# One inference step of a hybrid layer: sample states decoded early, key pages in other ring slots, head norms taken one by one

## The edit

The states' slots go from 10 and 11 to 2 and 3, and the key and value pages use slots 10 and 11 in place of 2 and 3, so that four of the six page slots wait for no block of w_in. Block 4 of w_in takes slots 2 and 3. The last block of w_in is cut in halves and mixed with the prompt's FoX attention. The sample's state steps go from the end of the list to just ahead of the prompt's HGRN2 heads; ScalarE does the decay and VectorE one fused multiply-add per head, in place of three VectorE operations per token. The HGRN2 heads are normed one by one. The split of the experts' bias goes from POOL to ACT and DVE, and its load from after the FoX norm to the softmax.

```diff
-    BLOCK_SLOT = [0, 2, 4, 8, 10, 4, 8]
+    BLOCK_SLOT = [0, 2, 4, 8, 2, 4, 8]
-    PAGE_SLOTS = (6, 7, 0, 1, 2, 3)
+    PAGE_SLOTS = (6, 7, 10, 11, 0, 1)
-        states = ring[:, 10:12, :]...
+        states = ring[:, 2:4, :]...
...
-        HALVES = [(QUARTER / 2, "block", n, m, k) for n in range(3, 6) for m in range(4) for k in range(2)]
+        HALVES = [(QUARTER / 2, "block", n, m, k) for n in range(3, 7) for m in range(4) for k in range(2)]
...
-        for m in range(4):
-            work(QUARTER, "block", 6, m)
+        for p, b in zip("aabababb", (0, 2, 0, 4, 2, 6, 4, 6)):
+            if p == "a":
+                work(0.0, "states", b)
+                work(0.0, "states", b + 1)
+            work(2.0 if p == "a" else 2.6, f"hgd_{p}", b)
         work(0.0, "w_out", 0)
         work(0.0, "w_out", 1)
         WORK += SOFT
...
+                if p == "e" and h == HH - 1:
+                    for c in range(HH - 2):
+                        work(0.5, "head_norm", c)
...
-        for p, b in zip("aabababb", (0, 2, 0, 4, 2, 6, 4, 6)):
-            work(2.0 if p == "a" else 3.0, f"hgd_{p}", b)
-            if (p, b) == ("a", 2):
-                work(0.0, "hg_sq", HH - 1)
+        work(0.5, "head_norm", HH - 2)
...
             load_w_in(2)
+            pages(cache_k, 0, 2, CPG * 2)
+            pages(cache_k, 0, 3, CPG * 3)
             load_w_in(3)
-            load_w_in(4)
-            for c in range(2, NS):
-                pages(cache_k, 0, c, CPG * c, (S("pt_mm"), 4 * (PAGE_SLOTS[c] // 2) + 4))
+            for c in range(4, NS):
+                pages(cache_k, 0, c, CPG * c, (S("pt_mm"), 4))
...
+            sp.wait_ge(S("z_ok"), 1)
+            for j in range(3):
+                load(b_up_rows[E * (j + 1):E * (j + 2), :], b_up[0], "bup_in")
...
+            sp.wait_ge(S("st_out"), 16)
+            for s in (2, 3):
+                expert(0, 0, True, s)
...
-            sp.wait_ge(S("st_out"), 16)
+            sp.wait_ge(S("pw_mm"), KC)
             for s in (10, 11):
                 expert(0, 0, True, s)
...
+            def states_f(b):
+                if b == 0:
+                    act.wait_ge(S("st_in"), 16)
+                for h in range(HH):
+                    f = A(states[:, b, h, :], states[:, b, h, :], ACT.Copy, scale=proj[:, HF + h, T + b:T + b + 1])
+                f.then_inc(S("st_f"), 1)
...
-                    TT(t, bank[6 + b % 2][:, :].rearrange("p (h v) -> p h v", h=HH), kb, M).then_inc(S("vb_used"), 1)
-                    d(TT(states[:, b, :, :], states[:, b, :, :], fb, M))
-                    dve.wait_ge(S("vb_used"), b + 1)
-                    TT(states[:, b, :, :], states[:, b, :, :], t, SU).then_inc(S("st_new"), 1)
+                    dve.wait_ge(S("st_f"), b + 1)
+                    for h in range(HH):
+                        last = STT(states[:, b, h, :], bank[6 + b % 2][:, h * P:(h + 1) * P], k_new_T[:, h, b:b + 1],
+                                   states[:, b, h, :], M, AD)
+                    last.then_inc(S("st_new"), 1)
...
+            def head_norm(h):
+                dve.wait_ge(S("hs_ev"), 4 + h + 1)
+                dve.reciprocal(rs4[1][:, h, :], rs4[1][:, h, :]).then_inc(S("hs_rstd"), 1)
+                dve.wait_ge(S("mix_gated"), h + 1)
+                dve.wait_ge(S("hs_rstd"), 4 + h + 1)
+                STT(heads(1)[:, h, :], heads(1)[:, h, :], gcols[:, GHG + h:GHG + h + 1], rs4[1][:, h, :], M, M)\
+                    .then_inc(S("mix_ok"), 1)
```

More of the change, by code:

```diff
@@ L167, in hybrid_layer_kernel @@
         STAGES = {
-            "pool_stage": ["const_a", "const_b", "const_c", "const_d", "new_rows", "bup_ok", "codes_ok"],
+            "pool_stage": ["const_a", "const_b", "const_c", "const_d", "new_rows", "silu_s", "codes_ok"],
             "pe_stage": ["g_ready", "ff_mm", "qnat_mm", "lfn_mm", "snew_mm", "st_o", "lgT_mm", "lg_mm", "rk_mm", "tot_mm"],
             "act_stage": ["lb_exp", "ff_exp", "ff_ln", "c8_ok", "snew_ok", "hf_sig", "f_ok", "knew_ok", "st_o_ev", "lgT_ok", "gT_ok"],
-            "dve_stage": ["lb_in", "ff_na", "ff_w", "lf_one", "lfT_ok", "q_nat", "lf_nat",
+            "dve_stage": ["lb_in", "ff_na", "ff_w", "lf_one", "lfT_ok", "q_nat", "lf_nat", "bias_0", "bias_1",
                           "stz_zero", "tot_ok", "list_ok", "moe_done"],
@@ L209, in hybrid_layer_kernel @@
         rep_rows = rstd[:, 0:256]
-        states = ring[:, 10:12, :].rearrange("p a (b h v) -> p (a b) h v", h=HH, v=P)
+        states = ring[:, 2:4, :].rearrange("p a (b h v) -> p (a b) h v", h=HH, v=P)
         k_rows, v_rows = rows[:, :, 0:512], rows[:, :, 512:1024]
@@ L229, in hybrid_layer_kernel @@
         rs4 = (arena_at(3712 + 4 * NT, 4 * NT).rearrange("p (c t) -> p c t", c=4), proj[:, HQ:HQ + 4, :])
-        NORM_BANKS = ((3, 2, 4, 3), (0, 1, 5, 6))
+        NORM_BANKS = ((3, 2, 4, 3), (3, 3, 3, 3))
         OUT_BANKS = ((2, 4), (0, 1))
@@ L273, in hybrid_layer_kernel @@
         order_no = small[:, 112:113]
+        minus_one = small[:, 113:114]
         rest = tuple(arena_at(512 * i, 512) for i in range(5))
@@ L282, in hybrid_layer_kernel @@
         b_down_sb = arena_at(6016, D)[0:E, :]
-        w_ple_sb = ring[:, 3, :].rearrange("p (c n) -> p c n", n=D)
-        p_rows = ring[:, 2, 0:3 * PLE].rearrange("p (i d) -> p i d", i=3)
+        w_ple_sb = ring[:, 11, :].rearrange("p (c n) -> p c n", n=D)
+        p_rows = ring[:, 10, 0:3 * PLE].rearrange("p (i d) -> p i d", i=3)
         p_T = hi_rows[:, :, :].rearrange("p a b -> p (a b)")[:, 0:2 * NT].rearrange("p (c t) -> p c t", c=2)
@@ L358, in hybrid_layer_kernel @@
                     work(0.0, "gates")
+                if half[1:] == ("block", 5, 3, 1):
+                    work(3.0, "hi_nat")
             for st in piece:
@@ L361, in hybrid_layer_kernel @@
         assert not HALVES
-        work(3.0, "hi_nat")
         PAGES, MUL = [], 5.2
@@ L391, in hybrid_layer_kernel @@
                     work(0.0, "hg_sq", h - 1)
-        for p, b in zip("aabababb", (0, 2, 0, 4, 2, 6, 4, 6)):
-            work(2.0 if p == "a" else 3.0, f"hgd_{p}", b)
-            if (p, b) == ("a", 2):
-                work(0.0, "hg_sq", HH - 1)
+        work(0.5, "head_norm", HH - 2)
         for j in range(NCHUNK):
             PAGES.append((T_V + 2.6 * j, 1.2, "seq_v", j))
+            if j in (2, 4, 7):
+                PAGES.append((T_V + 2.6 * j + 1.0, 0.0, "bias", j // 3 if j != 4 else 1))
             if j == NCHUNK // 2 - 1:
@@ L531, in _ @@
                 expert(0, 0, True, s)
-            v_free(2)
-            v_free(3)
+            v_free(10)
+            v_free(11)
             load(p_rows[:, 0:2, :], p_prompt[0, 0].rearrange("(i p) d -> p i d", p=P), "wple_in")
@@ L540, in _ @@
             load(b_down_sb, b_down[0], "wr_in")
-            sp.wait_ge(S("mix_ok"), 4)
-            for j in range(3):
-                load(b_up_rows[E * (j + 1):E * (j + 2), :], b_up[0], "bup_in")
             sp.wait_ge(S("h_mm"), KC)
@@ L547, in _ @@
                 expert(0, 0, True, s)
-            sp.wait_ge(S("st_out"), 16)
+            sp.wait_ge(S("pw_mm"), KC)
             for s in (10, 11):
-                expert(0, 0, True, s)
-            sp.wait_ge(S("pw_mm"), KC)
-            for s in (2, 3):
                 expert(0, 0, True, s)
@@ L593, in _ @@
             fill(eps, EPS)
+            fill(minus_one, -1.0)
             fill(ident[:, :], 0.0)
@@ L665, in _ @@
                 last.then_inc(S("k_mul"), 1)
[L667 to L679, removed]
+            gp.wait_ge(S("silu_sig"), 1)
+            gp.tensor_tensor(proj[:, HQ:HQ + 4, T:NT], proj[:, HQ:HQ + 4, T:NT], tmp4[:, :, T:NT], ALU.mult)\
+              .then_inc(S("pool_stage"), once("pool_stage", "silu_s"))
             gp.wait_ge(S("u_ready"), 2 * KC)
@@ L912, in hgd_a @@
                 if b0 == 0:
-                    pe.wait_ge(S("hg_ats"), HH)
-                    pe.wait_ge(S("hg_o_ev"), HH)
+                    pe.wait_ge(S("nat_ev"), 9)
+                    pe.wait_ge(S("fx_z"), FH)
+                    pe.wait_ge(S("fx_pt"), FH)
                 for b in (b0, b0 + 1):
                     if b >= 2:
-                        pe.wait_ge(S("vb_used"), b - 1)
+                        pe.wait_ge(S("st_new"), b - 1)
                     mm(bank[6 + b % 2][:, :], negsel[:, b, :], hi_rows[0:B, 2, :], start=True, stop=True)\
@@ L922, in hgd_b @@
                 if b0 == 0:
-                    pe.wait_ge(S("hg_S"), HH)
+                    pe.wait_ge(S("fx_o_ev"), FC)
+                    pe.wait_ge(S("pool_stage"), AT["silu_s"])
                 for b in (b0, b0 + 1):
@@ L936, in hg_b @@
                 if h == 0:
-                    pe.wait_ge(S("nat_ev"), 9)
-                    pe.wait_ge(S("fx_z"), FH)
-                    pe.wait_ge(S("fx_pt"), FH)
+                    pe.wait_ge(S("st_new"), B)
                 pe.wait_ge(S("hg_qk"), h + 1)
@@ L953, in hg_c @@
                 if h == 0:
-                    pe.wait_ge(S("fx_o_ev"), FC)
```

(87 more changed lines are left out.)

## What the kernel has to compute

```python
proj = u @ w_in                                  # [q | f | i | gate] of HGRN2, [q | k | v | forget] of FoX
f = lb + (1 - lb) * sigmoid(hf); k = 1 - f; v = hi; q = silu(hq)
S_t = diag(f_t) S_{t-1} + k_t v_t^T; o_t = S_t^T q_t      # per head; prompt in chunks, sample: one step from state_hgrn
o_h = head_rmsnorm(o, g_hg_out) * silu(hg)
o_f = softmax(q k^T / 8 + forget sums) v         # prompt: causal; sample: over cache_k, cache_v pages and itself
h = h + concat(o_h, head_rmsnorm(o_f)) @ w_out
h = h + moe(rmsnorm(h))                          # w_up 32 x 1024 x 2048, w_down 32 x 1024 x 1024
h = h + sigmoid(h @ w_ple_gate) * (p @ w_ple);  y = rmsnorm(h)
```

## The kernel as it stood

| What | Value |
|---|---|
| median of three runs | 1517.61 us |
| profiled execution, its own time | 1518.69 us |
| its span in the profile | 1516.9 us |
| mean granted TensorE clock | 0.931 of full speed |
| PE busy | 1293.9 us (85%) |
| DVE, ACT, POOL busy | 416.0, 227.6, 178.7 us |
| HBM read | 511.54 MB, 340 GB/s over the span |
| stage 500 to 1400 us | PE busy 806.78 us, DMA share 1.02, 417 GB/s |

### Its profile

The page is one execution under the profiler, slowest core; times in us unless marked ns, Lnnn a source line. Parts: engine busy times, 40 slices in busy tenths (PEclk is TensorE's granted clock), DMA queues, the critical chain, the costliest instruction groups (busy, mean ns, idle before and its releaser), DMA issues.

```text
span 1516.9 us, 17993 instructions
## 1 busy us (share of the span) xinstructions
PE 1293.9 (85%) x6461; PEld 611.6 (40%) x6461; DVE 416.0 (27%) x786; ACT 227.6 (15%) x448; POOL 178.7 (12%) x172
## 2 busy tenths in 40 slices
PE   6996877767987999988988888889889888898787
PEld 3674554125663334333333333233333333333346
DVE  3365546226644112011110210121102101201223
ACT  2221423111121101101101101011011010110111
POOL 4389960004000000000000000000000000000000
PEclk9997887767697999999999999999999999999898
DMA  9397667992435899999999999999999999999940
GB/s 322 110 355 269 218 212 270 372 396 57 148 130 206 347 416 418 418 418 416 419 418 418 416 419 419 416 417 419 419 416 417 419 419 416 418 418 418 415 161 29
DMA packets 130777, 516.62 MB, mean 341 GB/s; under 512 B 13666, under 2 KB 18579, under 8 KB 96851
## 3 DMA queue, kind: packets, MB, share of 16 engines
q1 hardware_dynamic: 120914, 501.65, 83.2%
q10 hardware_dynamic: 9680, 13.94, 2.7%
q0 software_dynamic: 144, 0.52, 0.1%
HBM read 511.54 MB, written 4.53 MB: 340 GB/s over the span
## 4 chain that ended last, share of the span: by engine, by line
PE 34%; DMA 25%; SPq 23%; DVE 7%; issue 4%; ACT 3%; POOL 3%; ACTq 0%; DVEq 0%; POOLq 0%
DMA ring<-in_w_up_dram 23%; SPq L516 11%; SPq L520 9%; PE bank L1125 6%; PE bank L1156 6%; PE bank L731 4%; PE bank L1100 3%; POOL ring L664 3%; SPq L484 2%; PE bank L1228 2%; PE bank L999 2%; DVE arena L1636 1%; PE bank L927 1%; DMA ring<-in_cache_v_dram 1%; PE bank L698 1%
## 5 line engine op out<-in xcount | busy, mean ns | idle before, releaser
L1125 PE MATMUL bank<-ring,proj 128*64 128x512 f32 x2112 | 491.7, 599 | 78.4 <-DMA ring<-in_w_up_dram 76.8
L1125 PEld LDWEIGHTS bank<-ring,proj 128*64 128x64 f32 x2112 | 138.1, 136 | 425.4 <-DMA ring<-in_w_up_dram 221.2
L1156 PE MATMUL bank<-ring,arena 128*64 128x512 f32 x1056 | 237.1, 602 | 6.7 <-ACT arena L1484 6.7
L1966 DVE TENSOR_SCALAR arena<-bank 128x512 f32<-128x512 f32 x33 | 22.8, 692 | 777.8 <-PE bank L1134 777.8
L1156 PEld LDWEIGHTS bank<-ring,arena 128*64 128x64 f32 x1056 | 73.7, 138 | 148.2 <-issue 139.6
L731 PE MATMUL bank<-uT,ring 128*128 128x264 f32 x448 | 119.0, 418 | 0.8 <-issue 0.8
L664 POOL TENSOR_TENSOR ring<-ring,rows 128x512 f32<-128x512 f32 x84 | 103.1, 1266 | 44.9 <-ACT rows L1316 27.1
L1480 ACT ACTIVATE arena<-arena 128x512 f32<-128x512 f32 x33 | 20.8, 630 | 563.2 <-DVE arena L1966 563.2
L731 PEld LDWEIGHTS bank<-uT,ring 128*128 128x128 f32 x448 | 88.0, 204 | 26.3 <-issue 9.5
L1636 DVE TENSOR_REDUCE arena<-ring 128x32 f32<-128x2048 f32 x32 | 72.6, 2280 | 23.1 <-POOL ring L664 23.1
L1100 PE MATMUL bank<-arena,proj 128*128 128x128 bf16 x816 | 60.5, 228 | 11.3 <-DVE arena L1945 11.3
(11 more groups left out here) (349 smaller groups left out, 977.6 us busy)
## 6 DMA issues: line engine op xcount, KB each, us to landing
ring<-in_w_up_dram SPq DMA_DIRECT2D x264, 1024.0 KB, 20.8
ring<-in_w_down_dram SPq DMA_DIRECT2D x132, 1024.0 KB, 23.7
ring<-in_cache_k_dram SPq DMA_DIRECT2D x128, 256.0 KB, 4.5
ring<-in_cache_v_dram SPq DMA_DIRECT2D x128, 256.0 KB, 4.6
ring<-in_w_in_dram SPq DMA_DIRECT2D x5, 2048.0 KB, 16.1
ring<-in_w_in_dram ACTq DMA_DIRECT2D x2, 2048.0 KB, 14.1
ring<-in_w_out_dram ACTq DMA_DIRECT2D x2, 2048.0 KB, 10.6
ring<-in_w_ple_gate_dram SPq DMA_DIRECT2D x2, 2048.0 KB, 10.4
```

The source lines that it names most:

```text
L1125: last = mm(bank[q][64 * hf:64 * hf + 64, :], x_slots[:, k, 64 * u:64 * u + 64], ring[:, k, q * 1024 + hf * 512:q * 1024 + hf * 512 + 512] ...
L1156: last = mm(bank[4][at:at + 64, :], hidden_T[:, (kk % 4) * P + (kk // 4) * 64:(kk % 4) * P + (kk // 4) * 64 + 64], ring[:, 8 + kk // 2, (k ...
```

## On the chip

The edit cost 1.0% of the run time.

The kernel after takes 1532.39 us (median of four runs, 1531.35 to 1535.05) against 1516.48 us in the same comparison for the kernel before. The ratio is 1.0101, with a 95% interval of 1.008 to 1.0123: slower by about 16 us, where 1496 us had been forecast.

A forecast was written before the change was run, and what follows sets the result against it. The experts' weights stream (DMA share 1.02) was to keep its length, so the serial stretch ahead counts: 25.7 + 4 - 10 = about 20 us, plus 2 us for an earlier softmax; 1517.6 - 22 gives 1496 us, range 1483 to 1509.

The forecast's parts named there:

- The serial stretch ahead of the experts sets the end: Experts' weights stream from 500 us (DMA share 1.02) keeps its length; its end moves with the first expert's start.
- The move frees 25.7 us behind the last value: Ahead of the second output projection, moving the sample's states off the chain of waits frees 403.93 - 378.23 = 25.7 us.
- 10 us of the heads' delay: Behind the value pages: the prompt's heads start later by some of the 23.6 us; 10 us of that come back.
- The value pages are bound by transfers and keep their length: Value pages in the prompt's attention: bound by DMA (share 1.03, 381 GB/s), so their length stays the same.
- Norming the heads one by one gives 4 us: Before the second output projection: first heads normed earlier, one small norm left behind the embedding product; about 4 us gained.
- The keys come sooner: Key pages: most of POOL's 17.63 us idle goes, key products end earlier; 2 us counted for an earlier softmax.
- The opposite side, about 1527 us,: TensorE sets the values' start; states push it back 23.6 us, plus heads' 10 us and write-back; slower had chance 0.04.
- the whole 23.6 us: The states' TensorE work, 11.1 + 12.5 = 23.6 us, moved ahead of the prompt's HGRN2 heads.

## Review

### Why the prediction was wrong

The main cause, outright: the sample's states, moved ahead of the prompt's heads, delay the value pages by more than their old place gives back. With the states put back to the end, the norm of the heads behind them, and the rest of the change kept, the kernel took 1508.38 us against 1532.39 us. The two traces split these 24.0 us: the last value sum stands at 356.37 us with the move and at 326.32 us without it, 30.05 us later, and the way from there to the second output projection is 77.13 us against 83.14, only 6.0 us shorter.

| Kernel | first head starts | last value sum | second output projection | from the sum to it | median us |
|---|---|---|---|---|---|
| before | 255.60 | 335.13 | 419.00 | 83.87 | 1516.48 |
| after | 302.38 | 356.37 | 433.50 | 77.13 | 1532.39 |
| after, w_out loaded ahead of the states | 285.69 | 348.11 | 423.76 | 75.65 | 1522.54 |
| after, heads denser in the lists | 302.23 | 353.70 | 411.92 | 58.22 | 1516.98 |
| after, both | 284.73 | 346.01 | 404.94 | 58.93 | 1505.93 |
| after, states back at the end | 247.73 | 326.32 | 409.46 | 83.14 | 1508.38 |

The times ahead of the last column are those of one profiled execution of each kernel, and the last column is the median; the profiled execution with denser heads was the fastest of its ten, 6.4 us under their median.

Point by point:

- **The serial stretch ahead of the experts sets the end.** Right. From the second output projection to the end it took 1097.9 us before and 1097.7 us after.
- **The move frees 25.7 us behind the last value.** Its size was nearly right (1.98 us of the 25.7 were a part of the first output projection that stands between the states' products), but the change does not collect it. With the heads placed more densely and w_out loaded early, about as much of the heads stands behind the last value as with the states at the end, and the way behind the last value sum is 58.93 us, 24.2 us shorter. In the change as made, the lists put nearly one more head there, and only 6.0 us are left. The forecast let 10 us of the heads' delay come back; the order alone cost 15.4 us (1532.39 to 1516.98 us with only the order of the lists changed).
- **The value pages are bound by transfers and keep their length.** This step failed most: the forecast put a longer value stream at nothing, and from the first value products to the last value sum it took 356.37 - 256.36 = 100.0 us, against 335.13 - 253.26 = 81.9 us before and 326.32 - 245.44 = 80.9 us with the states at the end. The first value products came near the old time (256.36 against 253.26 us), but only because the other parts of the change had made them earlier: against the 245.44 us with the states at the end, the move pushed them back by 10.9 us. For the rest, a ring slot is filled again only when its chunk has been used, and TensorE, in order, now ran the states' products between the chunks: in 250 to 275 us it was busy 25.00 of 25 us while the transfers ran at 142 GB/s, against 363 in the kernel before. SP waited 24.9 us for value products between 225 and 300 us, 9.0 us with the states at the end, and 18.4 us in the kernel before, whose softmax started 6.4 us later. A stream bound by transfers stays so only while its slots are freed in time. Against the kernel with the states at the end, 9.8 MB were missing at 283 us, by estimate 25 us at the later 387 GB/s. The states' write-back of 2.1 MB (8 x 4 x 128 x 128 x 4 bytes), now inside the value stream, is another 5 us by the same rate. Unrounded, the two make 30.7 us, against the 30.05 us by which the last value sum moved. The w_out load is part of those 9.8 MB: the kernel with the states at the end issues its 4 MB at 237 us, in 0.41 and 0.53 us.
- **The load of w_out** was not in the forecast at all. It stood behind the states in ScalarE's list and was issued at 280.96 us, right behind the states' write-back and with the transfers at a share of 1.07: 17.11 us to issue. Issued ahead of the states it took 0.41 and 0.53 us, and the kernel took 1522.54 us, 10 us less. The stall itself was mostly hidden: the first head came 16.7 us earlier, the last value sum only 8.3 us.
- **Norming the heads one by one gives 4 us.** It gave nothing here. Before, 407.82 - 403.37 = 4.5 us lay between the end of the states' work and the embedding product; after, 421.99 - 416.35 = 5.6 us lay between the end of the last head and it, since the third head's norm also fell behind that head and its reciprocal (1.81 us on VectorE) is waited for. With the states at the end and the four norms one by one behind them it was 398.20 - 390.75 = 7.5 us.
- **The keys come sooner.** Right, and by more than the 2 us counted: POOL's 17.63 us without pages vanished and the softmax started 6.4 us earlier. With the states at the end this shows: the kernel took 1508.38 us against 1517.96 us, ratio 0.9944 (0.9927 to 0.9961), and the last value sum came 8.8 us before that of the kernel before. How this gain divides among key slots, mixed w_in block, fused update and bias split was not tried.
- **The opposite side, about 1527 us,** for which, as for anything slower, a chance of 0.04 was left, came near the measured 1532 us, with half of the mechanism. It had the states in the in-order list hold up the values, with the heads' delay and the write-back on top, and so it was. But it took the start of the values to move by the whole 23.6 us, and the move shifted it by 10.9 us; the rest was lost between the chunks, as their slots were freed more slowly, which neither side had. That its number came so close is in part luck.

What is left open: even with w_out loaded early and the heads denser, the move is worth only 1508.38 - 1505.93 = 2.4 us, which is hardly clear of the spread (1506.28 to 1511.61 against 1501.10 to 1511.47), as the last value sum is still 346.01 - 326.32 = 19.7 us late. The transfers of that kernel ran at 252 GB/s from 237 to 283 us, (372 - 252) x 46 us = 5.5 MB less than with the states at the end. By estimate that is 14 us at 387 GB/s, and the write-back 5 us more; the two were not run apart.

TensorE's granted clock is a part that was not run apart either. From 239 to 242 us TensorE was busy for 0.14 of 3.00 us in the kernel after, and from 242 to 270 us, under the states' and the first value products, the granted clock was 0.50, the lower of its two levels (1.2 and 2.4 GHz). There a group of 16 of the states' products took 3.57 and 3.58 us (at 252.86 and 263.72 us), and 1.95 us at 274.79 us, where the clock was 1.00. With the states at the end the clock was 0.50 from 242 to 250 us and 0.85 from 250 to 275 us. So the states' products stood in the way of the value chunks for longer than at the higher level; how many us of the loss that is, no run shows.

### What to carry to other kernels

Before moving work ahead of a stream that is bound by transfers, ask what frees the stream's buffers: an engine that works its list in order and has something else between two chunks stops the refill, and a stream that stands still is lost time even if the engine is busy. Moving work earlier in an in-order list moves everything behind it later; write out which steps then stand behind the last transfer. Issue a large load ahead of a stream that fills the transfers, not in the middle of it.

### What the runs showed of the hardware

Issuing a transfer held the issuing engine for long in one place. The two w_out loads took ScalarE 0.39 and 0.53 us at 245 us in the kernel before, and 17.11 us together in the kernel after, right behind a 2.1 MB write-back on the same queue and beside the value stream (19.19 us with the heads placed more densely among the values). Which of the two neighbours held them up was not tried; issued ahead of both, they took 0.41 and 0.53 us. The Trainium skill, "DMA: Bandwidth & Descriptors", section "Issuing engines are not separate DMA queues", says that transfers started by different engines run on the same 16 DMA engines and interleave. The trace agrees: loads issued by ScalarE lengthened a stream issued by SP, and issuing them ahead of it brought the last value sum 8.3 us forward. The section also has the time to initiate a transfer as "usually small relative to the DMA itself"; here it was 17.11 us, more than the 10.9 us that the two loads' 4.2 MB would take alone at 387 GB/s by estimate, where from issue to landing they took 29.2 us (median of the two).
